# The retention gate's sigmoid as one ScalarE function, batched after the attention, in a two-layer hybrid decoder step

## The chip, the cores and the metric

The kernel runs on one core of one Trainium2 chip. The metric is the device time of one execution in microseconds (us), as the median of several runs. The engines are named as in the profile: PE is TensorE (matrix products; PEld its weight loads), ACT is ScalarE, DVE is VectorE, POOL is GpSimd, and SP is the engine that issues most DMA transfers. ACT issues some DMAs too; those show as ACTq. Every engine runs its own instructions strictly in program order, and engines wait for one another through semaphores.

## What is computed

Each of two layers projects 520 tokens (512 of a prompt in 4 tiles of 128, and 8 of a sample in a tile of their own) with one input projection, runs sparse attention on half of the columns and retention on the other half, and then an output projection and a feed-forward part. The part that matters here is the retention's gate:

```python
def retention_mixer(qb, kb, vb, gb, s0, g_ret_l):
    o, S = retention(qb, kb, vb, s0)          # chunks of 128 tokens, a running state S
    o = (o - mu) * lax.rsqrt(var + EPS)       # normalised per head
    o = o.reshape(B, T, W_B) * g_ret_l
    return (o * jax.nn.silu(gb)), S           # silu(g) = g * sigmoid(g)
```

The gate `gb` is 520 tokens by 512 columns of float32.

## The kernel before, in words

The input projection is computed in eight chunks, numbered c = 0 to 7: 0 is the indexer (324 columns), the others have 512 columns each, 1 to 3 the attention's q, k and v, 4 and 5 the retention's q and k, 6 the gate and 7 the retention's v. PE computes a chunk tile by tile (`project`), and after each group of products a function `between` puts other PE work in, so that PE is not idle: beside chunks 4 to 6 the attention's 32 steps (`beside_heads`), beside chunk 7 the retention itself (`beside_vb`). The order on every engine is written out by hand; nothing is scheduled by a planner.

Beside chunk 6, ACT copies each tile of the gate out of PSUM (`evacuate(6, t)`, line 1349) and at once computes exp(-g) of it into a scratch tile (line 1355). DVE, which also has the attention's steps to do (masked maximum line 1884, scaling of the probabilities line 1901), adds 1 (line 1910) and takes the reciprocal in two halves (line 1914) between attention steps: that is `sigmoid(t, part)`. POOL multiplies the gate by the gain `g_ret` (line 2475) as soon as the exponential has read it, and part 2 of `sigmoid` multiplies gate and sigmoid (line 1918). DVE also scales the keys (`decayed_keys`, line 1922).

When the attention ends, chunk 7 begins. Its first tile is the 8 sample tokens. Between its products PE turns q and then k of the retention into feature order: eight groups of four transposes (`transpose_group`, line 856), which use two PSUM banks in turn, so that group n + 2 waits until ACT has copied group n out (`take_groups`, line 1434):

```python
            def transpose_group(z, c0, c1):
                g = counts.get(tr_mm.num, 0) - past(tr_mm)
                if g >= 2:
                    pe.wait_ge(tr_read, past(tr_read) + g - 1)
```

After the groups ACT copies the sample tile of chunk 7 (`evacuate(7, 0)`), issues four small DMAs that spread the sample tokens' q, k and v over the partitions (`qr`, `kr`, `vr`; lines 1616 to 1619, semaphore `bounce`), and copies the next tiles of v. PE needs `evacuate(7, 1)` for the first chunk's state (`chunk_state(0)`, line 1066). DVE masks the chunk's scores (`decay_scores`, line 1957), works through four quarters of the sample tokens' state (`sample_state(0)` to `(3)`, lines 1935 to 1949; the first waits for `bounce`), and for each chunk updates the state (`next_state`, lines 1970 to 1979), centres the output (`centre`), and finishes it (`finish`, lines 2008 to 2013: scale and multiply by the gate). PE turns each finished chunk (`chunk_turn`, line 1093), which waits for `finish` of it:

```python
                if i >= 2:
                    if k == 1:
                        chunk_state(i - 2)
                    if k == 4:
                        chunk_output(i - 2)
                    if k == 5 and i >= 3:
                        chunk_turn(i - 3)
```

The functions that the change touches:

Of the kernel before, what the change touches and what calls it, by code (L numbers as in the profile page):

```python
# [15 lines left out]
ALU = mybir.AluOpType  # L16
# [21 lines left out]
NT = SEQ // P  # L38
# [190 lines left out]
def down_ready(q, which):  # L229
# [9 lines left out]
    vrep_mm=1, spt_mm=1, att_mm=32, pt_mm=32, pv_mm=32, as_mm=1, ra_mm=8, su_mm=4, o_mm=4, bt_mm=5, mt_done=16,  # L239
    stat_mm=6, st_mm=168, tok_std=6, proj_read=32, proj_p1=2, proj_c11=2, proj_p5=2, proj_u2=2, proj_u3=2, proj_c22=2, proj_c12=2,  # L240
    proj_c21=2, proj_scaled=6, in_sums=4, chunk_sums=8, tr_read=19, ts_read=3, dot_read=12, srelu_done=1,
    wm_ready=1, sp_exp=2, vrep_ready=2, spt_ready=1, p_exp=32, pt_ready=32, as_read=1, blk_read=4, gate_exp=5,
    gstd_ready=5, bt_read=5, sq_ready=64, wo_read=16, std_ready=6, h_ready=32, p1_ready=24, c11_act=20, f11_ready=16,
    f22_ready=16, f21_ready=16, f12_ready=16, rtok_ready=2, rope_done=25, wx_ready=1, comb_done=12, bias_ready=3,
    ssc_read=1, sbias_ready=1, smx_ready=2, sp_ready=2, om_ready=2, att_read=32, p_ready=32, gate_ready=5,
# [42 lines left out]
def build(nc, x, w_idx, w_all, gains, g_first, g_ret, cache_k, cache_v, cache_ki, state, pages, tab_cos, tab_sin,  # L288
# [3 lines left out]
    with ctx:  # L292
# [60 lines left out]
        def quarter(a, at):  # L353
            return a[:, at:at + 4 * 2 * P].rearrange("p (k n) -> p k n", n=2 * P)

        in1, in2, in3, in4 = quarter(gate_flat, 3 * W), quarter(mix_high, 0), quarter(mix_high, 2 * W), quarter(temps, 0)
        cs1, cs2 = quarter(kbd_flat, 0), quarter(kbd_flat, 2 * W)
        raw = [temps[:, i * W:(i + 1) * W] for i in range(3)]
        rt = p_sb
# [22 lines left out]
        caches = arena[:, BIG:BIG + CACHE]  # L382
        cring = [caches[:, i * 4 * L:(i + 1) * 4 * L] for i in range(CSLOTS)]
        st = caches[:, 0:2048]
        ps_s = rs
        mxs = sb("mxs", [P, 2]); nms = sb("nms", [P, 2]); sms = sb("sms", [P, 2]); ris = sb("ris", [P, 2])
        vrep = gate[:, 0:2, :]
# [16 lines left out]
        def sem(name):  # L404
            s = ctx.enter_context(nc.semaphore(name))
            if name in PER_LAYER:
                per_layer[s.num] = PER_LAYER[name]
            return s
# [72 lines left out]
        pt_ready = sem("pt_ready")  # L481
        pv_mm = sem("pv_mm")
        blk_read = sem("blk_read")
        gate_exp = sem("gate_exp")
        gain_ready = sem("gain_ready")
        gate_ready = sem("gate_ready")
        ra_mm = sem("ra_mm")
# [758 lines left out]
        def _(act):  # L1246
# [75 lines left out]
            def evacuate(c, i):  # L1322

                t = NT if c in BLOCKED else tile_order(c)[i]
                r = rows(t)
                if (c, i) in ((0, 0), (0, 2)):
                    act.wait_ge(rtok_ready, past(rtok_ready) + (2 if i else 1))
                act.wait_ge(proj_done, past(proj_done) + done_base(c) + i + 1)
                if c in (3, 7):
                    dst, sc = v_tok[0:r, t, :], 0  # L1330
                elif c == 6:
                    dst, sc = gate[0:r, t, :], 0
                elif c in BLOCKED:
                    dst, sc = tokens_of(c)[0:r, t, :], (1 if c == 5 else 0)
                else:
                    m = c * TILES + t
                    if m >= 3:
                        act.wait_ge(rope_done, past(rope_done) + m - 2)
                    dst, sc = raw[m % 3][0:r, 0:(W if c else W_IDX - NI)], 0
                pieces = sample_cols(c) if t == NT else [(0, W if c else W_IDX)]  # L1340
                for g, (c0, c1) in enumerate(pieces):
                    rr, end = slice(32 * g, 32 * g + r), (W if c else W_IDX - NI)
                    if c1 > end:
                        nc.scalar.activation(wi[0:r, t, :], ps[rr, bank_of(c, i), end - c0:c1 - c0], ACT.Copy,
                                             scale=rtok[rr, 2, t:t + 1]).then_inc(act_step, 1)
                        act.wait_ge(act_step, up(act_step))
                        c1 = end
                    done = proj_read if g == len(pieces) - 1 else act_step
                    nc.scalar.activation(dst[:, c0:c1], ps[rr, bank_of(c, i), 0:c1 - c0], ACT.Copy,  # L1349
                                         scale=rtok[rr, sc, t:t + 1]).then_inc(done, 1)  # L1350
                    act.wait_ge(done, up(done))
                if c == 6:
                    if t >= 3:
                        act.wait_ge(gate_ready, past(gate_ready) + t - 2)
                    nc.scalar.activation(raw[t % 3][0:r], gate[0:r, t, :], ACT.Exp, scale=-1.0).then_inc(gate_exp, 1)
                    act.wait_ge(gate_exp, up(gate_exp))

            def take_p1(c):

# [165 lines left out]
            for l in range(DEPTH):  # L1525
# [80 lines left out]
                evacuate(6, TILES - 1)  # L1606
                block_out(NT - 1)
                take_groups([qT[:, h, :] for h in range(4)])
                take_groups([kT[:, h, :] for h in range(4)])
                act.wait_ge(out_v, past(out_v) + 32)  # L1610
                evacuate(7, 0)

                zq = zr[1][0:NB, NT, :].rearrange("b (r d) -> b r d", d=32)
                zk = zr[0][0:NB, NT, :].rearrange("b (r d) -> b r d", d=32)
# [149 lines left out]
        def _(dve):  # L1764
# [136 lines left out]
                    v.tensor_scalar(p, p, rinv[:, c:c + 1], None, ALU.mult).then_inc(p_ready, 1)  # L1901
                    dve.wait_ge(p_ready, up(p_ready))

            def sigmoid(t, part):

                r = rows(t)
                e = raw[t % 3][0:r]
                if part == 0:
                    dve.wait_ge(gate_exp, past(gate_exp) + t + 1)
                    v.tensor_scalar(e, e, 1.0, None, ALU.add).then_inc(dve_step, 1)  # L1910
                    dve.wait_ge(dve_step, up(dve_step))
                if part < 2:
                    lo = e[:, part * W // 2:(part + 1) * W // 2]
                    v.reciprocal(lo, lo).then_inc(dve_step, 1)
                    dve.wait_ge(dve_step, up(dve_step))
                if part == 2:
                    dve.wait_ge(gain_ready, past(gain_ready) + t + 1)
                    v.tensor_tensor(gate[0:r, t, :], gate[0:r, t, :], e, ALU.mult).then_inc(gate_ready, 1)
                    dve.wait_ge(gate_ready, up(gate_ready))

            def decayed_keys(t):
                v.tensor_tensor(kbd[:, t, :].rearrange("p (h d) -> p h d", d=HD), zr[0][:, t, :].rearrange("p (h d) -> p h d", d=HD),
# [231 lines left out]
            def beside(c, i, s):  # L2154
# [28 lines left out]
                        rope(5, (None, 2, 3, 0)[s])  # L2183
                if (c, i, s) == (6, 1, 0):
                    rope(5, 1)
                if c == 6 and i and s:
                    sigmoid(i - 1, s - 1)

            sc = masks
            for l in range(DEPTH):  # L2190
# [68 lines left out]
                for c, i in ATT_BLOCKS:  # L2259
                    steps = head_steps(c, i)  # L2260
                    for s, (slot, step) in enumerate(steps):
                        attend(step)
                        beside(c, i, s)
                    if c == 6 and i:
                        for part in range(len(steps) - 1, 3):
                            sigmoid(i - 1, part)
                        decayed_keys(i - 1)
                sigmoid(TILES - 1, 0)
                sigmoid(TILES - 1, 1)
                sigmoid(TILES - 1, 2)  # L2270
                decay_scores(0)
                sample_state(0)
                sample_state(1)
                for c in range(NT):
                    next_state(c)
# [92 lines left out]
        def _(pool):  # L2368
# [83 lines left out]
            for l in range(DEPTH):  # L2452
# [18 lines left out]
                pool.wait_ge(gains_in, past(gains_in) + 32)  # L2471
                for t in range(TILES):
                    r = rows(t)
                    pool.wait_ge(gate_exp, past(gate_exp) + t + 1)
                    nc.gpsimd.tensor_tensor(gate[0:r, t, :], gate[0:r, t, :], gret[0:r, :], ALU.mult).then_inc(gain_ready, 1)
                    pool.wait_ge(gain_ready, up(gain_ready))
                for c in range(NT):
# [127 lines left out]
```

## Time and profile before

| what | value |
|---|---|
| median of 3 runs | 1572.76 us (1571.25 to 1574.04) |
| time of the profiled execution | 1573.14 us |
| its span in the trace | 1571.4 us |
| PE busy | 1547.7 us (98%) |
| DVE busy | 845.1 us (54%) |
| ACT busy | 450.0 us (29%) |
| POOL busy | 476.1 us (30%) |
| granted TensorE clock, mean | 0.999 |

The span is what the trace covers; the execution's own time is 1.7 us longer. Busy shares are over the whole span. What an engine other than PE costs depends on whether PE ends up waiting for it at one place or another.

### The profile page before, as it was taken

Reading aid. Unit: us, or ns where it says so; the run is one execution under the profiler, and the core shown is the slowest. Engines: PE = TensorE matmul, PEld = TensorE weight load, DVE = VectorE, ACT = ScalarE, POOL = GpSimd, SP = SyncE. Lnnn points to the kernel's source line nnn. Section 1 sums busy time; section 2 is a strip of 40 time slices with the busy share of each in tenths; the row PEclk is TensorE's granted clock in tenths of the full one; section 3 lists DMA queues with packets and bytes.
Section 4 is the critical chain, followed back from the end, with each engine's and each line's share of the span. In section 5 each row is a group of like instructions: output and inputs, shape, how many; then the busy total and the mean of one; then the engine's idle time right before and its main releaser. Section 6 shows DMA issues by size and latency. Waiting matters only on the chain.

```text
span 1571.4 us, 21618 instructions
## 1 busy us (share of the span) xinstructions
PE 1547.7 (98%) x7966; PEld 1154.9 (73%) x7966; DVE 845.1 (54%) x1708; ACT 450.0 (29%) x1045; POOL 476.1 (30%) x354
## 2 busy tenths in 40 slices
PE   8999999999999999999999999999999999999998
PEld 5445755688888888888844466556888888888887
DVE  4599679846652013333467977788366610132334
ACT  5222355225421003310242224551253200123101
POOL 0005201023653424345310051010146524234461
PEclk9999999999999999999999999999999999999999
DMA  6326311024332122222223272110243421322211
GB/s 211 131 72 215 135 55 54 3 86 133 131 112 88 74 108 81 86 73 84 94 72 108 81 235 89 54 55 14 74 147 122 135 80 54 112 103 81 80 55 55
DMA packets 52811, 150.40 MB, mean 96 GB/s; under 512 B 8250, under 2 KB 29506, under 8 KB 39394
## 3 DMA queue, kind: packets, MB, share of 16 engines
q1 hardware_dynamic: 45218, 140.65, 26.1%
q10 hardware_dynamic: 7488, 8.36, 1.5%
q8 instruction: 64, 1.05, 0.3%
q14 instruction: 41, 0.34, 0.1%
HBM read 139.79 MB, written 9.02 MB: 95 GB/s over the span
## 4 chain that ended last, share of the span: by engine, by line
PE 77%; DVE 18%; issue 2%; ACT 2%; POOL 0%; DMA 0%; ACTq 0%; DVEq 0%; POOLq 0%
PE ps L1186 46%; PE ps L806 9%; PE ps L1124 7%; PE ps L843 4%; DVE arena L1870 3%; DVE top L1868 3%; PE ps L771 1%; DVE x_feat L2024 1%; PE ps L784 1%; DVE arena L1814 1%; DVE arena L1816 1%; PE ps L971 1%; DVE rstd_ffn L1812 1%; PE ps L1082 1%; PE ps L994 1%
## 5 line engine op out<-in xcount | busy, mean ns | idle before, releaser
L806 PE MATMUL ps<-wring,h_feat 128*128 128x512 f32 (+1 forms) x704 | 316.3, 586 | 2.8 <-ACT h_feat L1309 2.5
L1186 PE MATMUL ps<-arena,wring 128*128 128x256 f32 (+1 forms) x1280 | 285.8, 382 | 0.3 <-DVE arena L2108 0.3
L1186 PEld LDWEIGHTS ps<-arena,wring 128*128 128x128 f32 x1280 | 243.0, 190 | 37.7 <-DVE arena L2108 1.1
L806 PEld LDWEIGHTS ps<-wring,h_feat 128*128 128x128 f32 x704 | 124.7, 190 | 125.7 <-issue 112.5
L2405 POOL TENSOR_TENSOR wring<-wring,arena 128x512 f32<-128x512 f32 (+1 forms) x48 | 78.8, 1641 | 345.3 <-PE ps L1186 321.9
L1186 PE MATMUL ps<-h_feat,wring 128*128 128x256 f32 (+1 forms) x768 | 176.6, 381 | 0.0
L1186 PEld LDWEIGHTS ps<-h_feat,wring 128*128 128x128 f32 x768 | 145.9, 190 | 21.6
L1186 PE MATMUL ps<-mix,wring 128*128 128x256 f32 (+1 forms) x512 | 120.2, 383 | 0.8 <-DVE p_sb L2082 0.8
L1186 PE MATMUL ps<-arena 128*128 128x264 f32 x512 | 119.1, 386 | 0.0
L1124 PE MATMUL ps<-mix,wring 128*128 128x256 f32 (+1 forms) x512 | 115.1, 384 | 0.8 <-ACT mix L1473 0.8
L2388 POOL TENSOR_TENSOR pt_sb<-pt_sb 128x256 f32<-128x256 f32 (+1 forms) x94 | 72.8, 774 | 126.4 <-ACT pt_sb L1283 123.1
L1186 PEld LDWEIGHTS ps<-arena 128*128 128x128 f32 x512 | 97.3, 190 | 16.4
L1186 PEld LDWEIGHTS ps<-mix,wring 128*128 128x128 f32 x512 | 97.2, 190 | 16.3 <-DVE p_sb L2082 1.2
L1124 PEld LDWEIGHTS ps<-mix,wring 128*128 128x128 f32 x512 | 96.5, 190 | 15.7 <-issue 1.2
L1349 ACT ACTIVATE arena<-ps,rtok 8x128 f32<-8x128 f32 (+3 forms) x112 | 54.4, 486 | 160.1 <-PE ps L806 149.5
L1514 ACT ACTIVATE arena<-arena 128x264 f32<-128x264 f32 (+1 forms) x96 | 40.4, 421 | 182.6 <-DVE arena L2108 131.7
L2405 POOL TENSOR_TENSOR arena<-wring 128x512 f32<-128x512 f32 (+1 forms) x48 | 79.4, 1653 | 35.2 <-DMA wring<-in_w_all 24.9
L2405 POOL TENSOR_TENSOR wring<-wring 128x512 f32<-128x512 f32 (+1 forms) x48 | 79.5, 1656 | 3.8
L2405 POOL TENSOR_TENSOR arena<-arena,wring 128x512 f32<-128x512 f32 (+1 forms) x48 | 79.4, 1655 | 3.8
L2459 POOL COPY arena<-kTs 128x4 f32<-128x4 f32 x16 | 3.5, 217 | 228.0 <-ACT kTs L1574 219.2
L1186 PE MATMUL ps<-h_feat,arena 128*128 128x264 f32 x256 | 62.2, 386 | 0.0
L1186 PE MATMUL ps<-mix,arena 128*128 128x264 f32 x256 | 62.2, 386 | 0.0
(251 smaller groups left out, 2041.8 us busy)
## 6 DMA issues: line engine op xcount, KB each, us to landing
wring<-in_w_all SPq DMA_DIRECT2D x108, 1024.0 KB, 5.1
arena<-in_cache_k SPq DMA_DIRECT2D x32, 256.0 KB, 5.2
arena<-in_cache_v SPq DMA_DIRECT2D x32, 256.0 KB, 4.4
o_k_out<-arena ACTq DMA_DIRECT2D x2, 1024.0 KB
o_v_out<-arena ACTq DMA_DIRECT2D x2, 1024.0 KB
arena<-in_state SPq DMA_DIRECT2D x2, 1024.0 KB, 4.8
o_rets_out<-arena ACTq DMA_DIRECT2D x2, 1024.0 KB, 9.8
wring<-in_w_idx SPq DMA_DIRECT2D x3, 648.0 KB, 4.9
```

The lines of the kernel that those rows point to most:

```text
L771: last = mm(ps[:, bank_of(0, t), 0:W_IDX], h_feat[:, k, token_cols(t)], wt, start=(k == 0), stop=(k == KD - 1))
L784: last = mm(ps[32 * g:32 * g + NB, bank_of(c, i), 0:c1 - c0], h_feat[:, k, SEQ:TOK], wt[:, (k % 4) * width + c0:(k % 4) * width + c1], sta ...
L806: last = mm(ps[:, bank_of(c, i), 0:width], h_feat[:, k, token_cols(t)], wt, start=(k == 0), stop=(k == KD - 1))
L843: last = mm(product_bank(c, n)[:, t, :], b, a, start=(opens(n) and k == 0), stop=(j == 3), skip_group_check=True)
L1124: last = mm(ps[:, item_bank(n), 0:span(h)], wring[u % SLOTS][:, (m % 2 * KD + k) * P:(m % 2 * KD + k + 1) * P], mix[:, k, HALVES[h]], star ...
L1186: last = mm(out, a[:, j, :], b, start=(opens(n) and j == 0), stop=(j == nk - 1), skip_group_check=True)
L1349: nc.scalar.activation(dst[:, c0:c1], ps[rr, bank_of(c, i), 0:c1 - c0], ACT.Copy, scale=rtok[rr, sc, t:t + 1]).then_inc(done, 1)
L1514: nc.scalar.activation(f, f, ACT.Relu).then_inc(act_step, 1)
L1868: v.max(t8, w).then_inc(dve_step, 1)
L1870: v.match_replace(w, t8, w, MARK).then_inc(dve_step, 1)
L2388: nc.gpsimd.tensor_tensor(ssum[:, hc], ssum[:, hc], sqr[added % 2][:, 0:span(h)], ALU.add).then_inc(sq_used, 1)
L2405: nc.gpsimd.tensor_tensor(dst, in0, in1, op).then_inc(s_ready, 1)
```

## The change

The gate's projection stays. The sigmoid is no longer put together from ACT's exponential and DVE's add and reciprocal: ACT computes it with its own Sigmoid function, in `gate_sigmoid(t)`, into buffers of its own (`gate_tmp`, four tiles in the upper half of `mix` and a fifth in the cache arena). Tiles 0 and 1 are done between the four q groups and the four k groups of transposes, tiles 2 to 4 between `evacuate(7, 0)` and the four small DMAs. POOL's multiplication with the gain waits for the sigmoid instead of the exponential. On DVE the three parts of `sigmoid` are gone from chunk 6; one multiplication per tile is left (`gate_mult`), tiles 0 and 1 ahead of `sample_state(0)` and tiles 2 to 4 behind it.

```diff
-                if c == 6:
-                    if t >= 3:
-                        act.wait_ge(gate_ready, past(gate_ready) + t - 2)
-                    nc.scalar.activation(raw[t % 3][0:r], gate[0:r, t, :], ACT.Exp, scale=-1.0).then_inc(gate_exp, 1)
-                    act.wait_ge(gate_exp, up(gate_exp))
+            def gate_sigmoid(t):
+
+                r = rows(t)
+                nc.scalar.activation(gate_tmp[t][0:r], gate[0:r, t, :], ACT.Sigmoid).then_inc(sig_ready, 1)
+                act.wait_ge(sig_ready, up(sig_ready))
...
                 take_groups([qT[:, h, :] for h in range(4)])
+                gate_sigmoid(0)
+                gate_sigmoid(1)
                 take_groups([kT[:, h, :] for h in range(4)])
                 act.wait_ge(out_v, past(out_v) + 32)
                 evacuate(7, 0)
+                for t in range(2, TILES):
+                    gate_sigmoid(t)
...
-            def sigmoid(t, part):
+            def gate_mult(t):
 
                 r = rows(t)
-                e = raw[t % 3][0:r]
-                if part == 0:
-                    dve.wait_ge(gate_exp, past(gate_exp) + t + 1)
-                    v.tensor_scalar(e, e, 1.0, None, ALU.add).then_inc(dve_step, 1)
-                    dve.wait_ge(dve_step, up(dve_step))
-                if part < 2:
-                    lo = e[:, part * W // 2:(part + 1) * W // 2]
-                    v.reciprocal(lo, lo).then_inc(dve_step, 1)
-                    dve.wait_ge(dve_step, up(dve_step))
-                if part == 2:
-                    dve.wait_ge(gain_ready, past(gain_ready) + t + 1)
-                    v.tensor_tensor(gate[0:r, t, :], gate[0:r, t, :], e, ALU.mult).then_inc(gate_ready, 1)
-                    dve.wait_ge(gate_ready, up(gate_ready))
+                dve.wait_ge(sig_ready, past(sig_ready) + t + 1)
+                dve.wait_ge(gain_ready, past(gain_ready) + t + 1)
+                v.tensor_tensor(gate[0:r, t, :], gate[0:r, t, :], gate_tmp[t][0:r], ALU.mult).then_inc(gate_ready, 1)
+                dve.wait_ge(gate_ready, up(gate_ready))
...
-                if c == 6 and i and s:
-                    sigmoid(i - 1, s - 1)
...
                     if c == 6 and i:
-                        for part in range(len(steps) - 1, 3):
-                            sigmoid(i - 1, part)
                         decayed_keys(i - 1)
-                sigmoid(TILES - 1, 0)
-                sigmoid(TILES - 1, 1)
-                sigmoid(TILES - 1, 2)
                 decay_scores(0)
+                gate_mult(0)
+                gate_mult(1)
                 sample_state(0)
+                for t in range(2, TILES):
+                    gate_mult(t)
                 sample_state(1)
...
-                    pool.wait_ge(gate_exp, past(gate_exp) + t + 1)
+                    pool.wait_ge(sig_ready, past(sig_ready) + t + 1)
```

How that moves ACT's instructions around the end of the attention: in the kernel before, from the copy of the last attention block to the first square root (`qr`, `kr`, `vr` are the spread sample tokens, rows of 8x128 the sample tile of chunk 7, `gn_var` the variances of the retention's output).

```order
L1459 ACTIVATE mix<-ps 128x4x128
L1434 ACTIVATE arena<-ps 128x512 x8
L1349 ACTIVATE arena<-ps,rtok 8x128 x4
L1616 DMA qr<-arena 128x1x32
L1617 DMA kr<-arena 128x1x32
L1619 DMA vr<-arena 64x1x64 x2
L1349 ACTIVATE arena<-ps,rtok 128x512 x2
L1467 ACT_TABLE_LOAD
```

The same piece of ACT's order in the changed kernel.

```order
L1461 ACTIVATE mix<-ps 128x4x128
L1436 ACTIVATE arena<-ps 128x512 x4
L1357 ACT_TABLE_LOAD
L1357 ACTIVATE mix<-arena 128x512 x2
L1436 ACTIVATE arena<-ps 128x512 x4
L1351 ACTIVATE arena<-ps,rtok 8x128 x4
L1357 ACTIVATE mix<-arena 128x512 x2
L1357 ACTIVATE arena<-arena 8x512
L1622 DMA qr<-arena 128x1x32
L1623 DMA kr<-arena 128x1x32
L1625 DMA vr<-arena 64x1x64 x2
L1351 ACTIVATE arena<-ps,rtok 128x512 x2
```

A table load and two sigmoids now stand between the two runs of four group copies, and three more sigmoids stand ahead of the four DMAs. The load ahead of the first square root, which was there before, stays.

DVE in the kernel before, from the sigmoid of the last full gate tile to the second quarter of the sample state (`kdec` is the key decay, `dm` the chunk mask, `kr,vr` opens a quarter of the sample state).

```order
L1910 TENSOR_SCALAR arena<-arena 128x512
L1914 RECIPROCAL arena<-arena 128x256 x2
L1918 TENSOR_TENSOR arena<-arena 128x512
L1922 TENSOR_TENSOR arena<-arena,kdec 128x512
L1910 TENSOR_SCALAR arena<-arena 8x512
L1914 RECIPROCAL arena<-arena 8x256 x2
L1918 TENSOR_TENSOR arena<-arena 8x512
L1957 TENSOR_TENSOR arena<-ps,dm 128x4x128 x2
L1935 TENSOR_TENSOR p_sb<-kr,vr 128x512
L1940 SCALAR_TENSOR_TENSOR arena<-arena,gam,p_sb 128x512
L1942 TENSOR_TENSOR p_sb<-arena,qr 128x512
L1945 TENSOR_REDUCE op<-p_sb 128x64
```

The same place on DVE in the changed kernel.

```order
L1919 TENSOR_TENSOR arena<-arena,kdec 128x512 x2
L1954 TENSOR_TENSOR arena<-ps,dm 128x4x128 x2
L1915 TENSOR_TENSOR arena<-arena,mix 128x512 x2
L1932 TENSOR_TENSOR p_sb<-kr,vr 128x512
L1937 SCALAR_TENSOR_TENSOR arena<-arena,gam,p_sb 128x512
L1939 TENSOR_TENSOR p_sb<-arena,qr 128x512
L1942 TENSOR_REDUCE op<-p_sb 128x64
L1915 TENSOR_TENSOR arena<-arena,mix 128x512 x2
L1915 TENSOR_TENSOR arena<-arena 8x512
L1932 TENSOR_TENSOR p_sb<-kr,vr 128x512
```

Adds and reciprocals are gone, and the five gate multiplications, which stood ahead of the chunk mask, now stand behind it: two ahead of the first quarter of the sample state and three ahead of the second. PE's and POOL's instructions keep their order.

## Rows read from the trace of the kernel before

**Rows 1.** The page: span, busy time by engine, shares of the chain that ended last

```profile
span 1571.4 us, 21618 instructions
...
PE 1547.7 (98%) x7966; PEld 1154.9 (73%) x7966; DVE 845.1 (54%) x1708; ACT 450.0 (29%) x1045; POOL 476.1 (30%) x354
...
PE 77%; DVE 18%; issue 2%; ACT 2%; POOL 0%; DMA 0%; ACTq 0%; DVEq 0%; POOLq 0%
```

**Rows 2.** Timeline of PE, layer 0, chunk 6: start, length, instruction, [idle before <-releaser]

```profile
244.00 1.88 PE L806 MATMUL ps<-wring,h_feat 128*128 128x512 f32 x4
...
250.23 1.09 PE L971 MATMUL ps<-pt_sb,arena 128*64 128x128 f32 x16 [0.85 <-ACT pt_sb L1447]
...
251.75 1.88 PE L806 MATMUL ps<-wring,h_feat 128*128 128x512 f32 x4
...
256.93 1.09 PE L971 MATMUL ps<-pt_sb,arena 128*64 128x128 f32 x16
```

**Rows 3.** Timeline of DVE, layer 0, chunk 6

```profile
242.67 1.75 DVE L1914 RECIPROCAL arena<-arena 128x256 f32<-128x256 f32 x1
244.46 0.69 DVE L1884 CUSTOM_DVE_ANT_0 s_sb<-ps,arena 128x512 f32<-128x512 f32 x1
...
246.64 0.69 DVE L1918 TENSOR_TENSOR arena<-arena 128x512 f32<-128x512 f32 x1
```

**Rows 4.** Timeline of ACT, layer 0, end of chunk 6 and chunk 7

```profile
260.89 0.63 ACT L1355 ACTIVATE arena<-arena 128x512 f32<-128x512 f32 x1
...
273.80 0.60 ACT L1434 ACTIVATE arena<-ps 128x512 f32<-128x512 f32 x1 [0.54 <-PE ps L856]
275.10 0.60 ACT L1434 ACTIVATE arena<-ps 128x512 f32<-128x512 f32 x1 [0.70 <-PE ps L856]
...
278.99 0.60 ACT L1434 ACTIVATE arena<-ps 128x512 f32<-128x512 f32 x1 [0.70 <-PE ps L856]
...
281.18 0.77 ACTq L1616 DMA_DIRECT2D qr<-arena  x1
...
283.95 0.69 ACT L1349 ACTIVATE arena<-ps,rtok 128x512 f32<-128x512 f32 x1 [2.80 <-PE ps L806]
...
297.75 1.28 ACT L1467 ACT_TABLE_LOAD   x1 [3.80 <-DVE gn_var L2001]
```

**Rows 5.** Timeline of PE, layer 0, chunk 7

```profile
277.00 0.60 PE L856 MATMUL ps<-idn,arena 128*128 128x128 f32 x4
...
285.17 1.05 PE L1066 MATMUL ps<-arena 128*128 128x128 f32 x8
...
302.10 1.08 PE L806 MATMUL ps<-wring,h_feat 128*128 128x512 f32 x2
303.01 0.65 PE L1093 MATMUL ps<-idn,arena 128*128 128x128 f32 x4
```

**Rows 6.** Timeline of DVE, layer 0, chunk 7

```profile
281.80 1.42 DVE L1957 TENSOR_TENSOR arena<-ps,dm 128x512 f32<-128x512 f32 x2 [3.21 <-PE ps L1052]
285.35 0.69 DVE L1935 TENSOR_TENSOR p_sb<-kr,vr 128x512 f32<-128x512 f32 x1 [2.12 <-DMA vr<-arena]
...
288.65 0.69 DVE L1935 TENSOR_TENSOR p_sb<-kr,vr 128x512 f32<-128x512 f32 x1
...
292.24 0.88 DVE L1970 COPY s_bd<-ps 64x256 f32<-64x256 f32 x2
...
302.26 0.69 DVE L2013 TENSOR_TENSOR arena<-arena 128x512 f32<-128x512 f32 x1
```

**Rows 7.** Timelines of POOL (gain) and DVE (a multiplication beside POOL's work)

```profile
268.46 1.52 POOL L2475 TENSOR_TENSOR arena<-arena,gret 128x512 f32<-128x512 f32 x1 [5.28 <-ACT arena L1355]
...
334.41 1.44 DVE L2011 TENSOR_TENSOR arena<-arena,gn_var 128x512 f32<-128x512 f32 x1
```

**Rows 8.** Timelines of DVE and PE, layer 1, chunk 7

```profile
1081.98 0.69 DVE L2013 TENSOR_TENSOR arena<-arena 128x512 f32<-128x512 f32 x1
...
1082.77 0.61 PE L1093 MATMUL ps<-idn,arena 128*128 128x128 f32 x4
```

More of the change, by code:

```diff
@@ L241 @@
     proj_c21=2, proj_scaled=6, in_sums=4, chunk_sums=8, tr_read=19, ts_read=3, dot_read=12, srelu_done=1,
-    wm_ready=1, sp_exp=2, vrep_ready=2, spt_ready=1, p_exp=32, pt_ready=32, as_read=1, blk_read=4, gate_exp=5,
+    wm_ready=1, sp_exp=2, vrep_ready=2, spt_ready=1, p_exp=32, pt_ready=32, as_read=1, blk_read=4, sig_ready=5,
     gstd_ready=5, bt_read=5, sq_ready=64, wo_read=16, std_ready=6, h_ready=32, p1_ready=24, c11_act=20, f11_ready=16,
@@ L356, in build @@
         in1, in2, in3, in4 = quarter(gate_flat, 3 * W), quarter(mix_high, 0), quarter(mix_high, 2 * W), quarter(temps, 0)
+        gate_tmp = [mix_high[:, t * W:(t + 1) * W] for t in range(NT)]
         cs1, cs2 = quarter(kbd_flat, 0), quarter(kbd_flat, 2 * W)
@@ L384, in build @@
         st = caches[:, 0:2048]
+        gate_tmp.append(caches[:, 3072:3072 + W])
         ps_s = rs
@@ L483, in build @@
         blk_read = sem("blk_read")
-        gate_exp = sem("gate_exp")
+        sig_ready = sem("sig_ready")
         gain_ready = sem("gain_ready")
```

## The prediction, made before the changed kernel was run

> **What bounds the kernel now.** The page comes first. PE is busy for 98% of the span, and the chain that ended last is PE for 77% and DVE for 18% [rows 1]. So an instruction off PE counts only where PE ends up waiting for it, and a relief counts only where PE waits today. The next view is therefore PE's timeline around the gate, chunk 6, and around the work that the change moves, chunk 7, to see where PE is idle and what it waits for; then ACT's and DVE's timelines over the same stretch.
>
> In chunk 6 PE waits for the sigmoid at one place per layer. The reader is to compare two runs of the same five pieces (products, scores, transposes, products, probabilities times values): from 244.00 to 250.23 they take 6.23 us, from 251.75 to 256.93 they take 5.18 us [rows 2]. The difference, 1.05 us, is all that PE loses there, and it loses it because DVE does the attention's masked maximum at 244.46, directly behind a 1.75 us reciprocal [rows 3]. The chain of work runs over DVE for some 24 us ahead of this place, but PE has other work under nearly all of that.
>
> In chunk 7 PE has no idle time before, but three margins are thin. The third k group of transposes starts at 277.00 [rows 5]; it needs the bank of the first k group, whose copy on ACT starts at 275.10 and takes 0.60 [rows 4]: 1.3 us to spare. The chunk state at 285.17 [rows 5] needs the v tile that ACT copies from 283.95 to 284.64 [rows 4]: half a microsecond. And the first turn of a finished chunk, at 303.01, starts 0.91 us behind the pair of products at 302.10, which lasts to 303.18 [rows 5]: no wait. But DVE finishes that chunk at 302.26 + 0.69 = 302.95 [rows 6]: no margin at all. Layer 1 has the same pair, 1081.98 + 0.69 = 1082.67 and 1082.77 [rows 8]. DVE has worked without a pause since 285.35, when the last small DMA landed [rows 6].
>
> **The change part by part.** Everything is for one layer, in layer 0's times, and left unshifted by the gain in chunk 6. The gap between neighbours is 0.04 (242.67 + 1.75 = 244.42, next at 244.46) [rows 3]; I take 0.03 to 0.04.
>
> *Removed from chunk 6.* Of a full tile DVE loses two reciprocals of 1.75 us and an add, and its multiplication of 0.69 moves [rows 3]; ACT loses an exponential of 0.63 [rows 4]. The masked maximum that came late comes some 3.5 us or more earlier, so PE gets back its 1.05 us and no more: **-1.05**. The reciprocals of the last two tiles end before DVE's 3.21 us of idleness ahead of 281.80 [rows 6], so their removal only makes that idleness longer: 0.
>
> *Table load and two sigmoids between the groups.* The sigmoid does not stand in the trace. Its bounds are the exponential of the same shape, 0.63 [rows 4], from above and below: the same engine, the same tile from SBUF to SBUF. I take 0.66 with its gap. The table load has a row, 1.28 [rows 4]. The copy of the fourth q group ends at 273.80 + 0.60 = 274.40 [rows 4]. With 1.28 + 2 x 0.66 and a gap, the first k group's copy starts at 277.03 instead of 275.10 and ends at 277.63. PE starts 0.05 behind, at 277.68 instead of 277.00: **PE waits 0.68.** Queued behind the waiting group on PE are the rest of chunk 7's products and the fourth k group.
>
> *Three sigmoids ahead of the DMAs.* The copy of the fourth k group moves by the same 0.68, from 278.99 to 279.67, and ends at 280.27. The copy of the sample tile takes 281.18 - 279.59 = 1.59 [rows 4], to 281.86; three sigmoids of 0.66 bring ACT to 283.84. The four DMAs are then issued from 283.84 instead of 281.18: 2.66 late. Their issue takes 283.95 - 281.18 = 2.77 [rows 4], and the v tile behind them on ACT is copied from 286.61 to 287.30. PE would be at the chunk state at 285.17 + 0.68 = 285.85 and starts at 287.35: **PE waits 1.50 more**, 2.18 in all so far.
>
> *DVE behind the DMAs.* The chunk mask ends at 281.80 + 1.42 + 0.68, about 283.9; the multiplications of tiles 0 and 1 end at 285.4. They cost nothing while the DMAs are out; with the old landing at 285.35 [rows 6] they would cost almost nothing too. The DMAs now land at 285.35 + 2.66 = 288.01, and that is when the first quarter of the sample state starts. It takes 288.65 - 285.35 = 3.30 [rows 6], to 291.31. Then come three gate multiplications, 3 x 0.72 = 2.16 (the row is 0.69 [rows 3]), to 293.47; they have no cover, since DVE is now the late engine. The second quarter takes 292.24 - 288.65 = 3.59 [rows 6], to 297.06, where the first state update stood at 292.24: DVE is **4.82 late**, and has no pause in which to catch up before the first chunk is finished. That comes at 302.95 + 4.82, and PE's first turn 0.05 behind, at 307.82 instead of 303.01: **PE is 4.81 late in all**. The 2.18 from above is inside this, not on top. What follows (second turn, output projection) is released by PE's and DVE's own work, which are now late by the same amount, so nothing is given back.
>
> *POOL.* Its five multiplications with the gain, at most 1.52 us each [rows 7], follow the sigmoids; the last begins at 283.8 or a little later and ends by about 287.5, ahead of the multiplications of tiles 2 to 4. But a DVE multiplication with both inputs in SBUF took 1.44 beside POOL's work [rows 7], where its like takes 0.69 [rows 6]. If one of those meets the first quarter, DVE is late by up to 0.75 more per layer. I take 0, since POOL should be done by then, and keep 0.75 for the range.
>
> *Sum.* 4.81 - 1.05 = 3.76 per layer, 7.5 for two. The profiled execution took 1573.14 us by itself (a span of 1571.4 and 1.7 around it), 0.4 above the median of the runs shown, 1572.76. The two give 1580.7 and 1580.3; I predict 1580.5.
>
> **A rule against the change.** The new load costs what its row shows, 1.28, and the row begins right behind DVE's release and at once gives way to the square root [rows 4]. The Trainium skill (ScalarE: Activation LUTs, What ACT_TABLE_LOAD costs) puts a drain of about 1.38 us beside the 1.28 us load at every switch of set. The trace agrees on the load and shows no drain, but there ACT had long been idle, and here it comes straight from a copy. By that rule ACT and DVE would be another 1.38 us late per layer, and the time would be about 1583.3.
>
> **The rivals.**
>
> *A dearer switch, 0.12.* The load behind a busy ACT costs as much as a second load, 1.28 more. PE's first wait, the DMAs and the DVE chain all move by it: 2 x 1.28 = 2.6 more, 1583.1. For it speaks that the only loads of the trace stand behind an idle stretch; against it that ACT waits for the end of each of its instructions anyway, so nothing is left to drain.
>
> *Only ACT's two waits count, 0.11.* If DVE can do its part ahead of the first turn in less than it took before, or PE's start at 303.01 hides a margin, PE pays 0.68 + 1.50 - 1.05 = 1.13 per layer: 1575.4, which is 0.15% and no difference that can be told. Against it stands that both layers show the same zero margin [rows 6, 8] and that DVE has no pause in between.
>
> *DVE's relief counts in full, 0.03.* Where DVE is on the chain that ended last, every microsecond taken from it might come off the end: two reciprocals and the multiplication, 4.2 per layer, or 1564.7. That needs PE to be idle beside DVE's chain in chunk 6; it decides if PE's loss there is over 4.9 us a layer, and rows 2 show 1.05. It also needs the DMAs to land as before.
>
> That the sigmoid shares the exponential's table, so that no load is needed, is excluded: the instruction order of the changed kernel has the load in it.
>
> **How the numbers follow.** The forecast has 0.72, with its own range from 1578.5 to 1582.5 (a gap here or there, runs of the same kernel 1.4 either side, contention with POOL up to 1.5). A mix of smaller troubles, all slower, has the last 0.02. The low end, 1577.0, takes in that part of DVE's lateness is made good (half of the way to the case of ACT's waits alone); the high end, 1584.0, takes in the dearer switch. A measurement of this kernel tells about 0.2%, 3.1 us, from no change. Slower: 0.72 + 0.12 + 0.02 = 0.86. Same: 0.11. Faster: 0.03.
>
> **What the profile of the changed kernel would show.** Right: PE's idle 0.85 in chunk 6 is gone; PE waits about 0.7 for a group copy in the middle of the k groups, about 1.5 for the v tile at the first chunk state, and 2.5 or more for DVE at the first turn; ACT has one load more per layer, right behind the fourth q group; DVE's first state update comes 3.8 us later than before in layer 0. Wrong: a first turn that does not wait for DVE, small DMAs that land as early as before, a gap beside the load, a sigmoid much above 0.66, or a chunk 6 that gains more than 1.05 us.

## The result, and the profile of the changed kernel

The changed kernel takes 1580.18 us (median of 5 runs, 1578.42 to 1582.33). The kernel before takes 1572.76 (5 runs on the same chip, 1571.25 to 1574.04). The ratio is 1.0046, with an interval from 1.0032 to 1.0061: it is slower by about 7 us, against the 7.5 of the sum.

From the page of the changed kernel:

```profile
span 1576.6 us, 21576 instructions
...
PE 1547.2 (98%) x7966; PEld 1153.2 (73%) x7966; DVE 804.2 (51%) x1678; ACT 453.0 (29%) x1047; POOL 477.1 (30%) x354
...
PE 77%; DVE 18%; ACT 2%; issue 1%; POOL 1%; DMA 0%; ACTq 0%; DVEq 0%; POOLq 0%
```

Beside [rows 1]: DVE has 40.9 us less to do, PE has as much as before, and yet the span is longer. The shares of the chain hardly differ, so the page alone doesn't show where the time went. That takes PE's timeline, with the waits in brackets.

PE, layer 0, chunks 6 and 7, and the first turn of layer 1:

```profile
242.95 1.88 PE L808 MATMUL ps<-wring,h_feat 128*128 128x512 f32 x4
...
248.13 1.09 PE L973 MATMUL ps<-pt_sb,arena 128*64 128x128 f32 x16
...
275.58 0.66 PE L858 MATMUL ps<-idn,arena 128*128 128x128 f32 x4 [0.53 <-ACT arena L1436]
...
285.32 1.16 PE L1068 MATMUL ps<-arena 128*128 128x128 f32 x8 [1.35 <-ACT arena L1351]
...
305.79 1.11 PE L1095 MATMUL ps<-idn,arena 128*128 128x128 f32 x4 [2.18 <-DVE arena L2010]
306.69 2.99 PE L808 MATMUL ps<-wring,h_feat 128*128 128x512 f32 x4
...
1088.41 0.66 PE L1095 MATMUL ps<-idn,arena 128*128 128x128 f32 x4 [2.18 <-DVE arena L2010]
1088.91 1.88 PE L808 MATMUL ps<-wring,h_feat 128*128 128x512 f32 x4
```

How to read it beside [rows 2] and [rows 5]: subtract the start of the same instruction before from the start after, and see where the difference changes. The five pieces in chunk 6 took 6.23; now 242.95 to 248.13, 5.18, and the wait of 0.85 is gone. The difference between an instruction's start here and its start before is called its offset below. In this profile PE stands 1.05 earlier from about 21 us on, before anything that was changed, and so 2.10 earlier behind chunk 6. Against that, three waits are new in chunk 7, and each names its releaser: ACT's copy of a k group (L1436), ACT's copy of the v tile (L1351), DVE's multiplication that finishes the first chunk (L2010). The turn stands at 305.79, where it stood at 303.01; 2.78 + 2.10 = 4.88 is lost between chunk 6 and there.

ACT, layer 0, chunk 7:

```profile
271.69 0.60 ACT L1436 ACTIVATE arena<-ps 128x512 f32<-128x512 f32 x1 [0.54 <-PE ps L858]
272.31 1.28 ACT L1357 ACT_TABLE_LOAD   x1
273.61 1.29 ACT L1357 ACTIVATE mix<-arena 128x512 f32<-128x512 f32 x2
274.93 1.23 ACT L1436 ACTIVATE arena<-ps 128x512 f32<-128x512 f32 x2
...
279.83 1.29 ACT L1357 ACTIVATE mix<-arena 128x512 f32<-128x512 f32 x2
281.15 0.63 ACT L1357 ACTIVATE arena<-arena 8x512 f32<-8x512 f32 x1
281.81 0.77 ACTq L1622 DMA_DIRECT2D qr<-arena  x1
...
284.58 0.69 ACT L1351 ACTIVATE arena<-ps,rtok 128x512 f32<-128x512 f32 x1 [2.80 <-issue]
```

The load begins 0.02 behind the end of the copy (271.69 + 0.60 = 272.29) and the first sigmoid 0.02 behind the end of the load (273.59): the switch costs its 1.28 and nothing else. A sigmoid takes 0.63 to 0.65, as the exponential of the same shape did [rows 4]. The fifth, on 8 partitions, takes 0.63 as well.

DVE, layer 0, chunk 7:

```profile
280.44 1.42 DVE L1954 TENSOR_TENSOR arena<-ps,dm 128x512 f32<-128x512 f32 x2 [20.16 <-PE ps L1054]
281.90 2.36 DVE L1915 TENSOR_TENSOR arena<-arena,mix 128x512 f32<-128x512 f32 x2
285.98 0.69 DVE L1932 TENSOR_TENSOR p_sb<-kr,vr 128x512 f32<-128x512 f32 x1 [1.72 <-DMA vr<-arena]
...
289.28 1.42 DVE L1915 TENSOR_TENSOR arena<-arena,mix 128x512 f32<-128x512 f32 x2
290.74 0.68 DVE L1915 TENSOR_TENSOR arena<-arena 8x512 f32<-8x512 f32 x1
291.45 0.69 DVE L1932 TENSOR_TENSOR p_sb<-kr,vr 128x512 f32<-128x512 f32 x1
...
295.04 0.88 DVE L1967 COPY s_bd<-ps 64x256 f32<-64x256 f32 x2
```

DVE now stands idle for 20.16 ahead of the chunk mask, with nothing to do for PE: this is the freed time, and it lies where no one waits for DVE. The sample state then starts when the last small DMA lands, at 285.98 (before 285.35 [rows 6], and 2.10 earlier in this profile's time, so 2.73 late). The three multiplications stand between its two quarters, 289.28 to 291.42. The first state update is at 295.04, before at 292.24.

One thing was not in the sum. In layer 0 the matmuls behind the 2.18 wait are slow: four products take 2.99, in layer 1 1.88. The windows behind the first turn show why (stretch, us, busy time of PE, its weight loads, DVE, ACT and POOL, granted clock, DMA share, GB/s):

```profile
304.00:306.00 2.00, 0.21 (x1) 0.22 (x2) 1.86 (x5) 0.00 (x0) 0.00 (x0) 0.88 0.00 0
306.00:308.00 2.00, 2.00 (x6) 1.37 (x6) 1.86 (x5) 0.00 (x0) 0.00 (x0) 0.50 0.00 0
308.00:310.00 2.00, 2.00 (x9) 0.73 (x9) 1.83 (x4) 0.22 (x1) 0.00 (x0) 0.77 0.00 0
```

The granted clock falls to 0.50, the 1.2 GHz level, at the end of the wait (it is already below 1.00 in the window that ends at 306.00), and is back after some 3.4 us. PE loses another 1.52 by it. In layer 1 the same wait is followed by a clock of 1.00.

### The profile page after: what moved, and what is told of

Read it like the earlier page. It is cut to its first block, busy times and chain, and to the rows that moved or that the text cites. A ratio compares the mean times of both kernels' runs of the same rounds, so it can differ in the third digit from the quotient of the medians.

```text
span 1576.6 us, 21576 instructions
## 1 busy us (share of the span) xinstructions
PE 1547.2 (98%) x7966; PEld 1153.2 (73%) x7966; DVE 804.2 (51%) x1678; ACT 453.0 (29%) x1047; POOL 477.1 (30%) x354
## 3 DMA queue, kind: packets, MB, share of 16 engines
q8 instruction: 64, 1.05, 0.3%
## 4 chain that ended last, share of the span: by engine, by line
PE 77%; DVE 18%; ACT 2%; issue 1%; POOL 1%; DMA 0%; ACTq 0%; DVEq 0%; POOLq 0%
PE ps L1188 46%; PE ps L808 9%; PE ps L1126 7%; PE ps L845 4%; DVE arena L1876 3%; DVE top L1874 3%; PE ps L996 1%; PE ps L973 1%; PE ps L986 1%; PE ps L773 1%; DVE x_feat L2021 1%; PE ps L786 1%; DVE arena L1822 1%; DVE arena L1820 1%; DVE arena L2098 1%
## 5 line engine op out<-in xcount | busy, mean ns | idle before, releaser
L1351 ACT ACTIVATE arena<-ps,rtok 8x128 f32<-8x128 f32 (+3 forms) x112 | 54.5, 486 | 162.3 <-PE ps L808 144.9
L2469 POOL TENSOR_TENSOR arena<-arena,gret 128x512 f32<-128x512 f32 (+1 forms) x10 | 14.3, 1432 | 175.7 <-ACT mix L1357 175.3
```

## The experiments

The theory on trial, D: three places in a chain each cost what PE waits for them, and the last one, DVE at the first turn, takes in the other two. The rival, A: ACT's load and sigmoids set the loss, and DVE's order doesn't matter. Each run takes one link out of the chain, or puts one link alone into the kernel before. Every time below is a median; the ratio is to the kernel before, run on the same chip (1571.39 for the first four, 1572.18 for the last three). Some of the kernels also try to mend the change.

| kernel | us | ratio, interval | over before, us |
|---|---|---|---|
| changed kernel, again | 1579.69 | 1.0053, 1.0039 to 1.0067 | +8.3 |
| gate multiplications later on DVE | 1575.82 | 1.0026, 1.0017 to 1.0035 | +4.4 |
| the same, and three sigmoids later on ACT | 1574.71 | 1.0023, 1.0014 to 1.0032 | +3.3 |
| second quarter of the sample state later | 1577.45 | 1.0040, 1.0026 to 1.0054 | +6.1 |
| sigmoids under the attention's tail | 1570.86 | 0.9987, 0.9978 to 0.9997 | -1.3 |
| before, three more multiplications on DVE | 1579.30 | 1.0049, 1.0036 to 1.0062 | +7.1 |
| before, small DMAs later | 1575.95 | 1.0022, 1.0012 to 1.0032 | +3.8 |

### The changed kernel again

No edit. 

> The changed kernel as it is, once more, on the chip on which the three next ones run. Theory D (DVE's chain: small DMAs 2.66 us late and three gate multiplications of 0.72 us without cover make the first turn late, 4.81 - 1.05 per layer): 7.5 us over the kernel before. In the first profile of it the granted clock also fell to 0.5 for some 3 us behind PE's 2.2 us wait at the first turn of layer 0, which cost 1.5 us, and did not fall in layer 1; if such a fall belongs to the wait, the profile shows it again in one layer or the other. Rival A (ACT's added work is what is paid, DVE's order does not matter): 7.5 us here too.

1579.69 us, +8.3. The first turn on PE:

```profile
305.81 0.66 PE L1095 MATMUL ps<-idn,arena 128*128 128x128 f32 x4 [2.18 <-DVE arena L2010]
306.31 1.88 PE L808 MATMUL ps<-wring,h_feat 128*128 128x512 f32 x4
```

and the window behind it:

```profile
306.00:308.00 2.00, 2.00 (x8) 0.88 (x7) 1.86 (x5) 0.00 (x0) 0.00 (x0) 1.00 0.00 0
```

The wait is the same 2.18 and the clock stays at 1.00 behind the turn, here in both layers; in this profile it falls at two other places instead, near 797 and near 927. So the waits belong to the kernel, and the fall of the clock is something that may or may not follow one of them.

### The gate's multiplications later on DVE

```diff
-        gate_tmp = [mix_high[:, t * W:(t + 1) * W] for t in range(NT)]
+        gate_tmp = [mix_high[:, t * W:(t + 1) * W] for t in range(2)] + p_sb[2:4]
...
                 sample_state(0)
-                for t in range(2, TILES):
-                    gate_mult(t)
                 sample_state(1)
...
+                    if c == 2:
+                        gate_mult(2)
                     finish(c)
+                    if c == 2:
+                        gate_mult(3)
+                        gate_mult(4)
```

> The changed kernel, with the gate multiplications of tiles 2 to 4 moved on DVE from behind the first quarter of the sample state to around the finish of chunk 2, where DVE idles (sigmoids 2 and 3 go to other buffers for that). ACT as in the changed kernel. Theory D: DVE is late by the DMAs alone, 2.66; ACT's two waits, 2.2, lie inside; (2.66 - 1.05) x 2 = 3.2 us over the kernel before, 4.3 under the changed one; PE's wait at the first turn shrinks from 2.2 to about 0.5. Rival A: no change against the changed kernel, 7.5 over the one before.

+4.4 us (2.7 to 5.5 by the ratio's interval), where A has the full loss. PE's first turn:

```profile
305.58 0.66 PE L1095 MATMUL ps<-idn,arena 128*128 128x128 f32 x4 [0.20 <-DVE arena L2010]
```

The wait has gone from 2.18 to 0.20, because DVE has some 2.1 us less ahead of it, and PE reached this place just as the changed kernel did: 0.68 and 1.55 late from ACT's two waits. By the timeline the net loss up to the turn is 1.66 and 1.61 per layer, 3.3 in all. Another 0.39 and 0.19 come by the end of the output projection. In layer 0 ACT's copies stand there behind its two small output DMAs, whose issue took 2.38 here and 1.40 in the kernel before. That issue time differs from run to run (1.38 to 2.38 in the profiles here), so not all of this belongs to the edit. A falls: half of the loss was three multiplications of 0.7 us on an engine that is busy for 51% of the span.

### The same, and the last three sigmoids later on ACT

On top of the edit above, behind the copy of the v tile instead of ahead of the small DMAs:

```diff
                 evacuate(7, 0)
-                for t in range(2, TILES):
-                    gate_sigmoid(t)
...
                 evacuate(7, 1)
+                for t in range(2, TILES):
+                    gate_sigmoid(t)
```

> As the one before, and the sigmoids of tiles 2 to 4 stand on ACT behind the small DMAs and behind the copy of the next v tile. Theory D: the DMAs are late by the table load's 0.68 alone, PE waits once for 0.68; (0.68 - 1.05) x 2 = 0.7 us under the kernel before. But POOL now multiplies beside the first quarters of the sample state; each of its three multiplications may hold DVE for up to 0.75, at most 4.5 us over both layers, and the trace will show it as longer DVE multiplications. Rival A: the sigmoids cost the same wherever they are, 7.5 over the kernel before.

+3.3 us (2.2 to 5.0): a miss for the first number of D, and within what it allowed for POOL. The small DMAs are early again and PE's wait for the v tile is gone. But the sigmoids release POOL's multiplications with the gain, and these now run beside the sample state. POOL:

```profile
284.67 5.06 POOL L2472 TENSOR_TENSOR arena<-arena,gret 128x512 f32<-128x512 f32 x3 [7.07 <-ACT p_more L1357]
```

DVE beside it, and its second quarter, behind the end of POOL's work at 289.73:

```profile
284.56 0.69 DVE L1932 TENSOR_TENSOR p_sb<-kr,vr 128x512 f32<-128x512 f32 x1 [0.67 <-DMA vr<-arena]
285.29 1.64 DVE L1937 SCALAR_TENSOR_TENSOR arena<-arena,gam,p_sb 128x512 f32<-128x512 f32 x1
286.96 1.63 DVE L1939 TENSOR_TENSOR p_sb<-arena,qr 128x512 f32<-128x512 f32 x1
288.63 1.04 DVE L1942 TENSOR_REDUCE op<-p_sb 128x64 f32<-128x512 f32 x1
...
290.44 0.75 DVE L1937 SCALAR_TENSOR_TENSOR arena<-arena,gam,p_sb 128x512 f32<-128x512 f32 x1
291.22 0.69 DVE L1939 TENSOR_TENSOR p_sb<-arena,qr 128x512 f32<-128x512 f32 x1
```

The same two operations take 1.64 and 1.63 beside POOL, 0.75 and 0.69 alone: 1.83 lost, and PE falls back by 1.82 and 1.80 at the first turn of the two layers (with waits of 1.65 and 1.63). That fits the Trainium skill (SBUF — State Buffer, SBUF: two separate sides), by which an operation of VectorE with two inputs in SBUF and one of GpSimd that reads SBUF want the same pair of ports, and one holds it for the length of an instruction. The trace agrees: the two operations with two such inputs stretch, and the reduction between them and the end of POOL's work, which reads one, takes its 1.04 as before.

### The second quarter of the sample state later on DVE

```diff
-                sample_state(1)
                 for c in range(NT):
...
-                    if c < 2:
-                        sample_state(c + 2)
+                    if c < 3:
+                        sample_state(c + 1)
```

> The changed kernel, with each later quarter of the sample state moved one chunk back on DVE (the second quarter, 3.59 us, then stands behind the first chunk's update and is no longer ahead of it... quarters 1, 2, 3 beside chunks 0, 1, 2). ACT and the gate multiplications as in the changed kernel. Theory D: ahead of the first turn stands still one quarter beside chunk 0, so DVE is ahead by 3.59 and late by 1.2 only; PE pays ACT's two waits alone: (0.68 + 1.5 - 1.05) x 2 = 2.3 us over the kernel before, with no wait at the first turn. Rival A: 7.5 over.

+6.1 us (4.1 to 8.5): a miss for D's 2.3, and nearer to A's number, but not for A's reason. At the first turn PE waits for nothing now, as D has it. What D did not have is a wait behind: the last quarter delays the sample's output on ACT's queue. ACT:

```profile
326.30 0.68 ACTq L1635 DMA_DIRECT2D arena<-op  x1
...
327.85 0.30 ACT L1469 ACTIVATE gn_var<-gn_var,eps 128x8 f32<-128x8 f32 x1 [7.22 <-issue]
```

DVE, which waits for this square root:

```profile
328.25 0.20 DVE L2005 RECIPROCAL gn_var<-gn_var 128x8 f32<-128x8 f32 x1 [2.04 <-ACT gn_var L1469]
```

PE at the output projection:

```profile
343.68 3.72 PE L1126 MATMUL ps<-mix,wring 128*128 128x256 f32 x16 [0.99 <-ACT arena L1485]
```

That DMA was issued at 318.99 in the kernel before. Now ACT stands behind it for 7.22, the square root of chunk 2's variances is late, the sample's own square root behind it too, and PE loses 1.26 in layer 0 and 1.52 in layer 1 in the projection, nearly all in one wait per layer (0.99, and 1.45 in layer 1) for ACT's copies. A wait that was taken away at one place came back at another.

### The sigmoids under the attention's tail

The sigmoids between ACT's last copies of the attention, where it waits for PE, and all multiplications in DVE's idleness ahead of the chunk mask:

```diff
                         beside(c, i, s)
+                        if step == NT * NH:
+                            gate_sigmoid(0)
+                        if step == NT * NH + 1:
+                            gate_sigmoid(1)
+                            gate_sigmoid(2)
+                gate_sigmoid(3)
                 evacuate(6, TILES - 1)
+                gate_sigmoid(4)
...
+                for t in range(TILES):
+                    gate_mult(t)
                 decay_scores(0)
-                gate_mult(0)
-                gate_mult(1)
```

(the sigmoids and multiplications at their other places are removed). 

> The changed kernel with the same Sigmoid function, but other places: the table load and sigmoids 0 to 2 on ACT between the last copies of the attention's tail, right behind the last exponential (ACT idles there for 2.0 and 1.6 us), sigmoids 3 and 4 around the copy of the last gate tile where the exponentials stood; all five gate multiplications on DVE ahead of the chunk mask, where DVE idles for 20 us. Groups, small DMAs and sample state then stand as in the kernel before. Theory D: nothing is late, only chunk 6's gain is left, 1.05 per layer: 2.1 us under the kernel before, about 9.6 under the changed one. Rival A: the added load and sigmoids cost something here too, up to 1.3 us per layer for the load: at or above the kernel before.

1570.86 us in the median of 12 runs, ratio 0.9987 (0.9978 to 0.9997): the fastest of all kernels here. ACT:

```profile
259.46 0.19 ACT L1454 ACTIVATION_READ_ACCUMULATOR p_more<-s_sb,neg_mx 128x1 f32 x1
...
261.01 1.28 ACT L1357 ACT_TABLE_LOAD   x1
262.31 0.63 ACT L1357 ACTIVATE mix<-arena 128x512 f32<-128x512 f32 x1
263.68 0.60 ACT L1449 ACTIVATE pt_sb<-ps 128x512 f32<-128x512 f32 x1 [0.74 <-PE ps L996]
264.31 1.30 ACT L1357 ACTIVATE mix<-arena 128x512 f32<-128x512 f32 x2
265.84 0.60 ACT L1449 ACTIVATE pt_sb<-ps 128x512 f32<-128x512 f32 x1 [0.22 <-PE ps L996]
```

The copies at L1449 still wait for PE (0.74, 0.22), so the load and the sigmoids ahead of them cost PE nothing. DVE:

```profile
271.93 0.68 DVE L1918 TENSOR_TENSOR arena<-arena 8x512 f32<-8x512 f32 x1 [1.26 <-POOL arena L2470]
281.30 1.42 DVE L1957 TENSOR_TENSOR arena<-ps,dm 128x512 f32<-128x512 f32 x2 [8.70 <-PE ps L1054]
...
284.85 0.69 DVE L1935 TENSOR_TENSOR p_sb<-kr,vr 128x512 f32<-128x512 f32 x1 [2.13 <-DMA vr<-arena]
```

The multiplications are over 8.70 ahead of the chunk mask, and the DMAs land at 284.85. That is 0.50 before the 285.35 of [rows 6], and PE stands 0.49 earlier here as well, so they land as they did before. What is left is the gain in chunk 6 alone. Against A this is the strongest run: load, sigmoids and multiplications are all still there, and the loss is not. Of the 2.1 us that chunk 6 gives by the sum, 1.3 show in the medians, and the interval (0.5 to 3.5) holds them. In the profile PE loses 0.49 of them again in layer 1's output projection, where the issue of ACT's two output DMAs took 2.23 (1.75 before).

### The kernel before, with three more multiplications on DVE

```diff
                 sample_state(0)
+                for _ in range(3):
+                    v.tensor_tensor(rt[1][:], gate[:, 0, :], gate[:, 1, :], ALU.mult).then_inc(dve_step, 1)
+                    dve.wait_ge(dve_step, up(dve_step))
                 sample_state(1)
```

Their result is used by nothing. 

> The kernel before, with three idle multiplications of 128x512 (both inputs in SBUF, 0.72 each) put on DVE behind the first quarter of the sample state; their result is not used, the outputs stay. Theory D: the margin at PE's first turn is zero, so all 2.16 come through: PE waits 2.16 there in both layers, 4.3 us over the kernel before; if a fall of the granted clock follows a wait of this length, up to 1.5 us more in a layer. Rival (the margin is larger than the trace shows): less than 2 us.

+7.1 us (5.7 to 9.7 by the interval). PE in layer 0 and layer 1:

```profile
304.94 0.66 PE L1093 MATMUL ps<-idn,arena 128*128 128x128 f32 x4 [2.02 <-DVE arena L2013]
...
1085.94 0.66 PE L1093 MATMUL ps<-idn,arena 128*128 128x128 f32 x4 [1.98 <-DVE arena L2013]
```

and two windows behind these turns:

```profile
306.00:308.00 2.00, 2.00 (x4) 0.67 (x2) 1.90 (x4) 0.00 (x0) 0.00 (x0) 0.50 0.00 0
...
1088.00:1090.00 2.00, 2.00 (x8) 0.75 (x8) 1.90 (x4) 0.58 (x1) 0.00 (x0) 0.50 0.00 0
```

The turns come 2.20 and 2.14 later by the added work of 2.16, so the margin at the first turn was zero, as [rows 6, 8] had it. Then the clock falls in both layers, and each fall costs 1.67 more: 2.20 + 2.14 + 2 x 1.67 = 7.7, and 7.1 was measured. The waits alone would be 4.3.

### The kernel before, with the small DMAs later

```diff
                 evacuate(7, 0)
+                for _ in range(3):
+                    nc.scalar.activation(p_sb[2], gate[:, 0, :], ACT.Copy).then_inc(act_step, 1)
+                    act.wait_ge(act_step, up(act_step))
```

Three copies with no use take the place of the three sigmoids, with no load and nothing more on DVE. 

> The kernel before, with three idle copies of 128x512 on ACT (about 0.66 each) between the copy of the sample tile and the small DMAs; results not used, outputs stay. Theory D: the DMAs and the v tile behind them are 1.98 late; PE waits about 1.5 less the margin of 0.5 to 0.7 at the first chunk state, thus 1.3 to 1.5, and the rest of 1.98 at the first turn: 1.98 per layer, 4.0 us over the kernel before. Rival (the DMAs' landing does not matter for PE): 1.3 to 1.5 per layer, 2.6 to 3.0.

+3.8 us (1.9 to 5.0). PE:

```profile
287.64 1.16 PE L1066 MATMUL ps<-arena 128*128 128x128 f32 x8 [1.34 <-ACT arena L1349]
...
305.96 0.66 PE L1093 MATMUL ps<-idn,arena 128*128 128x128 f32 x4 [0.21 <-DVE arena L2016]
```

PE loses 1.50 and 1.49 at the chunk state and 0.48 and 0.45 at the first turn: 1.98 and 1.94, 3.9 in all. So a delay of ACT ahead of the DMAs reaches PE by two ways at once, and the longer one, over the DMAs and DVE, counts. The rival's 2.6 to 3.0 are inside the interval of the times; what tells against them is the second wait on the timeline.

## Why the prediction was right

Its steps against PE's offsets in the changed kernel's profile, layer 0 and layer 1:

| step of the sum | predicted | measured |
|---|---|---|
| chunk 6, masked maximum early | -1.05 | -1.05, -1.06 |
| k group, load and two sigmoids | 0.68 | 0.68, 0.68 |
| first chunk state, v tile | 1.50 | 1.57, 1.55 |
| rest, to DVE's end of the first chunk | 2.63 | 2.63, 2.61 |
| per layer | 3.76 | 3.83, 3.78 |

*Chunk 6.* Right in cause and size. DVE's 40.9 us came off a queue that PE needs at one place per layer.

*Load and sigmoids.* The bound from the exponential was the value, and the load cost its own row. The rival of a dearer switch fell, and with it the rule named beside it, of the Trainium skill (ScalarE: Activation LUTs, What ACT_TABLE_LOAD costs): here the load stands right behind a copy, and there are 0.02 on either side of it and no drain. The measurement decides, for a kernel in which ACT waits for each of its instructions anyway.

*The v tile.* 0.07 more than the sum. Another 0.28 comes between there and the first turn, 0.11 at the chunk state itself and 0.17 at the chunk output, both on PE; since the turn waits for DVE, it is inside the last row. That is why the wait at the turn was 2.18, 2.35 by the offset, and not "2.5 or more".

*DVE.* The sum had DVE 4.82 late with no pause to catch up, and PE waited out the whole. The rival in which only ACT's waits count fell with it: with the multiplications moved, PE's wait at the turn went from 2.18 to 0.20, and with them alone added to the kernel before, PE was 2.20 late. "DVE's first state update 3.8 later" was 2.80; the 1.0 between is the earlier start of PE in this profile from 21 us on (1.05), not a part of the change that failed. The rival of DVE's relief in full fell on chunk 6's 1.05.

*POOL.* Taken as 0 in the changed kernel, rightly, by where it stood: its contention met the gate's own multiplications 0 and 1 (2.36 for two, 1.42 alone), which end at 284.26, ahead of the DMA that DVE waits for until 285.98. But the price held ready for it was too small. "Up to 0.75 more per layer" counted one operation; where the sample state did meet POOL, it was 1.83.

*The clock.* Not in the prediction. A fall adds 1.52 to one layer of the profiled run and nothing behind the same waits in the second set. How often it falls over all executions can be estimated from their mean granted clocks. A profile with no fall has 1.000 (the kernel with three sigmoids later on ACT), one with a single fall 0.998 to 0.999, one with two 0.997 to 0.998: a fall takes about 0.001 off the mean. The ten executions of the changed kernel have 0.9982 on average in either set, the 21 of the kernel before on the same chip as the second set 0.9992. So the changed kernel has, by this estimate, about one fall more per execution, some 1.7 us. Where in the kernel it comes isn't shown. With the timeline's 7.6 for two layers that makes 9.3; the medians gave +7.4 (interval 5.0 to 9.6) and +8.3 (6.1 to 10.5). So the mechanism is right step by step, but that the first median lies within 0.1 of the sum's 7.5 is partly luck: a term of about 1.7 was missing, and scatter of the same size hid it.

The profiled spans differ by only 5.2 us, less than the sum. Three things that aren't parts of the change go the other way: PE's earlier start (1.07); a fall of the clock in the kernel before's own profile (0.85 and 0.94 of full speed in the windows from 920 to 936 us, 1.7, with 0.4 more for a longer wait just ahead of it); and a wait of PE for DVE in its feed-forward part (0.79 at 1256.73, 1.0 by the offset), which comes in some profiles of either kernel and not in others. That is why the offsets are read step by step, and the verdict is left to the times.

## What to carry to other kernels

A function that is cheaper by itself can cost more by where it must stand. Here 40.9 us of DVE's work bought 2.1 us of PE's time, and a table load, five sigmoids and three multiplications, put ahead of things that PE needs, took back 9.7 (4.88 and 4.84). Before moving work, find the margin of the next thing that PE takes from that engine, also over the DMAs that the engine issues; and look for the stretch where the engine waits for PE, since there the same work was free. If a move takes a wait away, follow the queue behind the moved work: the later quarter paid at the output projection for what it gained at the turn.

## What the runs showed of the hardware that was not expected

A wait of PE of about 2 us can cost nearly twice its length. Behind the first turn, waits of 1.98 to 2.18 us were followed by a granted clock of 0.50, the 1.2 GHz level, in three of six cases (the changed kernel 1 of 4 turns in its two profiles, the kernel before with more multiplications 2 of 2), and each time it stayed there for about 3.4 us and PE lost 1.5 to 1.7 more. Behind waits of 1.65 and less at the same place it stayed at 1.00. What decides between the cases stays open.

Short falls of the clock also come behind shorter waits, such as the one from 920 to 936 us in the kernel before, where PE's longest wait was 1.17, and at other places in other runs. They blur a single profile by some microseconds, about as much as the effects studied here. So does the issue of ACT's two small output DMAs, which took 1.38 to 2.38 us for the same instructions.
